# Fourteen of 22 feed-forward pairs by seven products of half size, and the gate by one activation, in a one-core layer kernel

### What is the reference?

```python
hn = rmsnorm(x, p['norm_ffn_pre']) * (1 + sc2) + sh2
gate, up = jnp.split(hn @ p['w_ffn_in'], 2, axis=-1)
gate, ffn_new = causal_dwconv(gate, ffn_ctx, p['ffn_conv_w'], p['ffn_conv_b'])   # width 3 over positions
f = (jax.nn.silu(gate) * up) @ p['w_ffn_out']
x = x + g2 * rmsnorm(f, p['norm_ffn_post'])
```

### What does the change do?

Pairs 0 to 5, 20 and 21 are computed as before. For the pairs 6 to 19 the two weight tiles (other half as row 1, gate as row 2; two halves of the contraction each) and the tokens (two halves of the contraction, two halves of the columns) are taken as 2 x 2 blocks, and the product is formed by seven block products, each 4 steps of three matmuls over 272 columns, with sums of weight blocks (S1 to S4, new for every pair) and sums of token blocks (N1, N2, T3, T4, made once). The partial sums are passed on inside PSUM: ScalarE copies a bank into another, or into `u2`, VectorE writes one difference into PSUM, and the next product accumulates on top. In these pairs the low parts of the weights are made by VectorE instead of GpSimd, on ScalarE the first tap is added, and the high and low parts of the results are made after all fourteen pairs. In all pairs ScalarE computes x sigmoid(x) in one activation, in place of the tanh and VectorE's multiplication; the taps are no longer halved beforehand.

The diff, cut to its core:

```diff
@@ -1541,7 +1541,10 @@
 
             O0 = len(src)
             F0, Z0, END = O0 + KB, O0 + KB + 2 * FT, O0 + KB + 3 * FT
-            src += ([i["w_out"][n] for n in range(KB)] + [i["w_ffn_in"][n] for n in range(2 * FT)] +
+            SF, SP = 6, 14
+            S0T, S1T = F0 + 2 * SF, F0 + 2 * (SF + SP)
+            src += ([i["w_out"][n] for n in range(KB)] +
+                    [i["w_ffn_in"][n ^ 1 if 2 * SF <= n < 2 * (SF + SP) else n] for n in range(2 * FT)] +
                     [i["w_ffn_out"][n] for n in range(FT)])
...
+            with ExitStack() as ms:
+                wide_lo = sb(ms, "wide_lo", [P, FT - KB, TW], F32R)
+            wide32 = sb(st, "wide32", [P, FT - KB, TW])
             with ExitStack() as ms:
...
+                def sums_of(j, part):
+
+                    n = 2 * j + part
+                    t = wide_hi[:, 2 * n:2 * n + 2, :] if n < 7 else hp_hi[:, KB - 2:KB, :]
+                    return t.rearrange("p a b -> p (a b)")
+
+                N1, N2, T3, T4 = range(4)
+                whole = wide32[:, FT - 2 * KB:, :]
...
+                def gated32(f):
+
+                    if f < SF:
+                        return sl[f % 2][:]
+                    return wide32[:, f - KB if f >= KB else FT - 2 * KB + f, :]
...
+
+                def half_slot(item, p, bufs):
+
+                    pos, part = PLACE[item] if item != "S4" else ((2, 0), (3, 1))[p % 2]
+                    return bufs[SLOTS[pos]][:, HK * part:HK * (part + 1), :]
+
+                stage = {"S1": tmp[1], "S2": tmp[2], "S3": th, "S4": sb(ms, "s4", [P, HC])}
...
+                def tile_of(row, p):
+
+                    return S0T + 2 * p + (row == 2)
+
+                def raw_of(item, p):
+                    row, col = int(item[1]), int(item[2])
+                    return raw_w[w.raw_slot(tile_of(row, p))][:, HC * (col - 1):HC * col]
+
+                def banks(p):
+
+                    return range(4 * (p % 2), 4 * (p % 2) + 4)
...
+                        w.split_lo(pool, F0 + 8)
+                        last_columns(2)
+                        w.split_lo(pool, F0 + 9)
...
+                        last_columns(5)
+                        pool.wait_ge(w.lo_done, tile_count(2, SP - 1))
+                        for n in range(S1T, S1T + 3):
+                            w.split_lo(pool, n)
+                        last_columns(SF + SP)
...
 
                         def round_hi(f):
                             act.wait_ge(ff_s, f + 1)
-                            act.activation(wide(f, 0), sl[f % 2][:], ACT.Copy).then_inc(fhi_s, 1)
...
+                        def gate_of(f):
+                            act.wait_ge(fcv_s, f + 1)
+                            if 2 <= f < SF + 2:
+                                act.wait_ge(flo_s, f - 1)
+                            elif f >= 2:
+                                act.wait_ge(ff_s, f - 1)
+                            for a, b in ((0, 0), (S0, GS0)):
+                                L = S if a else T
+                                ins = act.activation(sl[f % 2][:, a:a + L], cvf[f % 2][:, b:b + L], ACT.Silu)
+                            ins.then_inc(fsl_s, 1)
...
+                        def raw_hi(item, p):
...
+                                act.wait_ge(prod_s, done(1 if item == "A11" else 2, p - 1))
+                            act.activation(hi_of(item, p), raw_of(item, p), ACT.Copy).then_inc(
+                                shi_s if item == "A11" else w.hi_done, 1)
+
+                        def sum_hi(item, p):
...
+                                act.wait_ge(w.used, F0 + {"S1": 9, "S2": 10, "S3": 12}[item])
+                            else:
+                                act.wait_ge(prod_s, done({"S1": 5, "S2": 6, "S3": 7}[item], p - 1))
+                            act.activation(hi_of(item, p), sum_of(item), ACT.Copy).then_inc(shi_s, 1)
+
+                        def evict_right(p):
+
+                            f, x = SF + p, banks(p)[0]
+                            act.wait_ge(prod_s, done(7, p))
...
+                            r = fr[f % 2][:, LEAD:]
+                            act.activation(fst[:, f, :].rearrange("p (a b) -> p a b", a=2),
+                                           psum[:, x, HW - 2 * S:HW].rearrange("p (a b) -> p a b", a=2)[:, :, S - 2:S], ACT.Copy,
+                                           scale=-1.0).then_inc(last_s, 1)
+                            act.activation(r[:, HW:T], psum[:, x, 0:T - HW], ACT.Copy, scale=-1.0)
+                            act.activation(r[:, GS0:GW], psum[:, x, T - HW:HW], ACT.Copy, scale=-1.0).then_inc(fe_s, 1)
+
+                        def first_tap(p):
+                            f = SF + p
+                            r = fr[f % 2]
+                            act.activation(r[:, LEAD + GS0 - 2:LEAD + GS0], fpar[:, f, 4:6], ACT.Copy).then_inc(ctx_s, 1)
+                            act.wait_ge(ctx_s, p + 1)
+                            act.wait_ge(fe_s, f + 1)
+                            act.wait_ge(c21_s, p + 1)
+                            act.activation(cvf[f % 2][:], r[:, 2:2 + GW], ACT.Identity, bias=fpar[:, f, 3:4],
+                                           scale=fpar[:, f, 0:1]).then_inc(tap_s, 1)
+
+                        def copy_p1(p):
+                            x, y, _, _ = banks(p)
+                            act.wait_ge(prod_s, done(1, p))
+                            act.wait_ge(ff_s, SF + p - 1)
+                            act.activation(psum[:, y, 0:HW], psum[:, x, 0:HW], ACT.Copy).then_inc(t1_s, 1)
+
+                        def copy_u2(p):
+                            act.wait_ge(prod_s, done(6, p))
+                            if p >= 2:
+                                act.wait_ge(d_s, p - 1)
+                            act.activation(u2[p % 2], psum[:, banks(p)[0], 0:HW], ACT.Copy).then_inc(u2_s, 1)
+
+                        def copy_u4(p):
+                            x, _, u, _ = banks(p)
+                            act.wait_ge(prod_s, done(5, p))
+                            act.activation(psum[:, u, 0:HW], psum[:, x, 0:HW], ACT.Copy).then_inc(u4_s, 1)
...
+                        for p in range(SP):
+                            more = p + 1 < SP
+                            if p >= 1:
+                                evict_right(p - 1)
+                            sum_hi("S2", p)
+                            sum_hi("S1", p)
+                            copy_p1(p)
+                            if more:
+                                raw_hi("A11", p + 1)
+                            sum_hi("S3", p)
+                            raw_hi("A22", p)
+                            if p == 1:
+                                round_hi(SF - 1)
+                            if p >= 1:
+                                first_tap(p - 1)
+                            copy_u2(p)
+                            if more:
+                                raw_hi("A12", p + 1)
+                            gate_of(SF + p - 1)
+                            copy_u4(p)
+                            sum_hi("S4", p)
...
                         dve.wait_ge(in_s, 16)
 
-                        link(dve, dve.tensor_scalar(fpar[:, :, 0:4], fpar[:, :, 0:4], 0.5, None, ALU.mult))
-
...
+                        def restore(q):
+
+                            tiles = slice(2 * q, 2 * q + 2)
+                            dve.tensor_tensor(whole[:, tiles, :], hq_hi[:, tiles, :].bitcast(F32), hq_lo[:, tiles, :].bitcast(F32),
+                                              ALU.add).then_inc(tadd_s, 1)
...
+                        def column_sums():
+                            n1, n2, t3, t4 = (block4(sums32(j)) for j in range(4))
+                            dve.wait_ge(tadd_s, 4)
+                            dve.tensor_tensor(n1, quarter(0, 0), quarter(0, 1), ALU.subtract).then_inc(tadd_s, 1)
+                            dve.wait_ge(tadd_s, 5)
+                            dve.scalar_tensor_tensor(out=n2, in0=n1, scalar=-1.0, in1=quarter(1, 1), op0=ALU.mult,
+                                                     op1=ALU.subtract).then_inc(tadd_s, 1)
+                            dve.tensor_tensor(t3, quarter(1, 1), quarter(0, 1), ALU.subtract).then_inc(tadd_s, 1)
+                            dve.wait_ge(tadd_s, 7)
+                            dve.scalar_tensor_tensor(out=t4, in0=n2, scalar=-1.0, in1=quarter(1, 0), op0=ALU.mult,
+                                                     op1=ALU.subtract).then_inc(tadd_s, 1)
+
+                        def lo(item, p):
...
+                                dve.wait_ge(shi_s, hi_count(item, p))
+                            whole_ = raw_of(item, p) if item[0] == "A" else sum_of(item)
+                            dve.tensor_tensor(lo_of(item, p), whole_, hi_of(item, p).bitcast(F32), ALU.subtract).then_inc(
+                                w.lo_done if item == "A22" else slo_s, 1)
+
+                        def add_s1(p):
+                            wait_raw(dve, 2, p)
...
```

(260 more changed lines are left out.)

196 lines of the change are left out of this document (148 added, 48 removed).

### What does the profiler show before the change?

How to read it: one execution, slowest core, us unless ns; L and a number is a source line. 1 busy time by engine, 2 the same in 40 slices (tenths; PEclk the granted TensorE clock), 3 DMA queues, 4 the chain that set the end, 5 groups by cost and what they waited for, 6 DMA issues and landing times. The chain is left out here.

```text
span 1356.2 us, 24868 instructions
## 1 busy us (share of the span) xinstructions
PE 1290.5 (95%) x10169; PEld 1220.6 (90%) x10169; DVE 794.5 (59%) x1368; ACT 524.8 (39%) x1019; POOL 520.7 (38%) x317
## 2 busy tenths in 40 slices
PE   3889999999999999999999999999899999999996
PEld 2789889999999999898989999877899999999996
DVE  4465257889879899884881003377655555531224
ACT  5323444545545445453642122452333333312221
POOL 0133233233233333332854434542455544425341
PEclk8999989999999999998999999999999999999998
DMA  9287343342434333434423232661232223314211
GB/s 378 82 281 247 105 146 97 112 122 95 124 118 123 118 121 104 118 95 173 148 92 94 79 94 78 241 242 50 65 94 80 92 83 90 94 49 117 87 47 66
DMA packets 78193, 164.11 MB, mean 121 GB/s; under 512 B 29600, under 2 KB 45632, under 8 KB 73712
## 3 DMA queue, kind: packets, MB, share of 16 engines
q1 hardware_dynamic: 78080, 162.52, 37.9%
HBM read 146.95 MB, written 16.01 MB: 120 GB/s over the span
## 5 line engine op out<-in xcount | busy, mean ns | idle before, releaser
L182 POOL TENSOR_TENSOR w_lo<-raw_w,w_hi 128x1024 fp32r<-128x1024 f32 x130 | 323.5, 2489 | 487.8 <-ACT w_hi L176 487.8
L203 PE MATMUL psum<-hp_hi,w_hi 128*128 128x256 f32 (+1 forms) x1236 | 376.8, 305 | 11.9 <-POOL w_lo L182 4.2
L203 PE MATMUL psum<-hp_lo,w_hi 128*128 128x256 f32 (+1 forms) x1236 | 361.1, 292 | 0.0
L203 PE MATMUL psum<-hp_hi,w_lo 128*128 128x256 f32 (+1 forms) x1236 | 360.9, 292 | 0.0
L203 PEld LDWEIGHTS psum<-hp_hi,w_hi 128*128 128x128 f32 x1236 | 238.1, 193 | 23.5 <-issue 14.0
L203 PEld LDWEIGHTS psum<-hp_lo,w_hi 128*128 128x128 f32 x1236 | 238.2, 193 | 0.9
L203 PEld LDWEIGHTS psum<-hp_hi,w_lo 128*128 128x128 f32 x1236 | 237.8, 192 | 0.0
L176 ACT ACTIVATE w_hi<-raw_w 128x1024 fp32r<-128x1024 f32 x132 | 139.5, 1057 | 228.9 <-PE psum L203 189.1
L203 PE MATMUL psum<-hq_hi,w_hi 128*128 128x272 f32 (+1 forms) x448 | 131.0, 292 | 3.3 <-DVE mrg L1759 3.2
L203 PE MATMUL psum<-hq_hi,w_lo 128*128 128x272 f32 (+1 forms) x448 | 129.5, 289 | 0.0
L203 PE MATMUL psum<-hq_lo,w_hi 128*128 128x272 f32 (+1 forms) x448 | 129.3, 289 | 0.0
(11 more groups left out here) (333 smaller groups left out, 2840.1 us busy)
## 6 DMA issues: line engine op xcount, KB each, us to landing
raw_w<-in_w_grp SPq DMA_DIRECT2D x58, 512.0 KB, 3.7
raw_w<-in_w_ffn_in SPq DMA_DIRECT2D x44, 512.0 KB, 3.6
raw_w<-in_w_ffn_out SPq DMA_DIRECT2D x22, 512.0 KB, 3.6
acs_b<-mem_acs SPq DMA_DIRECT2D x8, 1096.0 KB, 5.6
ada<-in_w_ada SPq DMA_DIRECT2D x8, 1024.0 KB, 16.0
ada_g<-in_w_ada SPq DMA_DIRECT2D x8, 1024.0 KB, 7.3
raw_w<-in_w_ssm SPq DMA_DIRECT2D x16, 512.0 KB, 3.6
ada_o<-in_w_ada SPq DMA_DIRECT2D x8, 1024.0 KB, 8.0
```

The source lines that it names most:

```text
L182: eng.tensor_tensor(flat(w_lo[self.hl_slot(n)]), raw_w[self.raw_slot(n)][:], flat(w_hi[self.hl_slot(n)]).bitcast(F32), ALU.subtract).then_ ...
L203: mm = pe.matmul(psum[:, 2 * s + h, 0:b - a], w, x[:, a:b], start=first and j == 0, stop=last and j == 2)
```

### What were the times without the change?

| | |
|---|---|
| device time, median of 3 runs | 1352.85 us (1352.07 to 1355.22) |
| device time of the profiled execution | 1358.06 us |
| span of the profiled execution | 1356.2 us |
| TensorE busy | 1290.5 us (95%), 10169 matmuls |
| VectorE busy | 794.5 us (59%) |
| ScalarE busy | 524.8 us (39%) |
| GpSimd busy | 520.7 us (38%) |
| chain that ended last | TensorE 8%, of it the helper line of the matmuls 7%; VectorE 1% |

### Did it help?

Faster: a run takes 1.3% less time than it did.

| | before | after |
|---|---|---|
| device time, median | 1354.03 us (1352.07 to 1355.42, 4 runs) | 1337.98 us (1331.89 to 1338.31, 4 runs) |
| profiled execution: device time, span | 1358.06 us, 1356.2 us | 1337.87 us, 1335.8 us |
| matmuls | 10169 | 10001 |

The ratio is 0.9872, 95% interval 0.984 to 0.9904: the change makes the kernel 13 to 22 us faster, 16 us by the medians. 168 matmuls fewer are 14 pairs times 12.

The account below looks back on a forecast made before the run. The prediction took VectorE to bound the changed pairs at 11.0 us instead of TensorE's 12.0 us: 14 us gained, less 2 us for entering and leaving, net 12 us. Predicted 1341 us, range 1332 to 1354 us.

Parts of the forecast that it names:

- The saved matmuls, 14 x 1.5 = 21 us: Fourteen pairs: 84 matmuls of 125 ns instead of 96, 10.5 us a pair instead of 12.0 us, alone giving back 21 us.
- So VectorE, not TensorE, sets the pace, and with handshakes I take 11.0 us: Fourteen pairs: VectorE, splitting weights too, needs 10.8 us a pair, 11.0 us with handshakes, so 14 us are gained.
- VectorE as the limit right behind TensorE: Follow-up expectation with 9 more matmuls a pair left out: if VectorE limits next, pairs come 9.9 us apart, about 1330 us.
- I take 2 us: Entering and leaving the fourteen pairs: token sums on VectorE and the last pair's gate before TensorE goes on cost 2 us.
- ScalarE at some 8 us a pair: Fourteen pairs: ScalarE, by its 661 ns for 544 columns, stays at some 8 us a pair.
- GpSimd's pass gone from beside the taps: Fourteen pairs: GpSimd's 2.39 us pass, beside which a tap took 2.89 us instead of 0.79 us, no longer runs there.
- The way to the other side: Fourteen pairs: in-order ScalarE and VectorE queues leave TensorE waiting 1.6 us more, 12.6 us a pair, about 1363 us; slower 0.13.

### Why was the prediction right, and where it was not?

The forecast was 1341 us, 12 us less than before; the measurement is 1338 us, ratio 0.9872 (0.984 to 0.9904). The main cause is the one that was forecast: 12 of 96 matmuls fall away in each of fourteen pairs, in a stretch in which TensorE runs without a gap. It takes 10.5 us for a pair after the change and took 12.0 us before, 125 ns a matmul both times; that is 21.0 us. With one product run twice, so that 96 matmuls were back and all else stayed, the kernel took 1354.8 us, 1.0015 of the kernel before.

- The saved matmuls, 14 x 1.5 = 21 us: right. The stage from the third pair to the output product became 19.8 us shorter, in one trace of each kernel.
- "So VectorE, not TensorE, sets the pace, and with handshakes I take 11.0 us": this step was wrong. VectorE's load was estimated at 10.8 us a pair by adding up the durations of its operations, and each of those durations was right (0.68 us for 512 columns, 0.79 us for a tap; in the trace they add up to 10.9 us). But operations that don't read each other's results overlap by 0.08 us: low parts and sums start 0.60 us apart. So VectorE was busy for 9.83 us of 10.5 us, and TensorE set the pace, without a gap in the windows. With the old gate arithmetic put back, which loads VectorE to 20.67 of 21.00 us, the pairs still came 10.5 us apart. The forecast gain of 14 us in the pairs should have been 21 us. The overlap could be seen in the trace of before, in the timeline of VectorE in one direct pair:

```profile
1090.59 2.89 DVE L2322 SCALAR_TENSOR_TENSOR cvf<-fr,fpar,cvf 128x548 f32<-128x548 f32 x1
1093.40 0.71 DVE L2313 TENSOR_TENSOR wide_lo<-fs,wide_hi 128x544 fp32r<-128x544 f32 x1
```

The second starts at 1093.40 us, the first ends at 1093.48 us. The Trainium skill, Vector Engine (DVE) Microarchitecture Reference, section 5.2 on measured stream behaviour, gives 1.0417 ns a column and about 75 ns an instruction for instructions back to back, measured there on 32-bit integers; an estimate from it for 512 columns is 0.61 us. The 0.60 us from start to start here agrees with it, while 0.68 us is the recorded length of one instruction.

- VectorE as the limit right behind TensorE: not decided. With 9 more matmuls a pair left out, the pairs came 9.82 us apart instead of the 9.4 us of the matmuls, VectorE was busy for 98%, and TensorE had gaps in each pair. But what ended most of these gaps was a copy by ScalarE that stands late in its queue, and VectorE's low part was ready within 0.1 us of it.
- "I take 2 us" for entering and leaving: too small, and the cost lies at the entry alone. Four new stops of TensorE cost 3.7 us with the slower matmuls behind them; leaving cost nothing. Not foreseen was that TensorE needs less time around the first pair's gated result. In the kernel before it waited 2.5 us for it, and the new activation alone shortened that wait by 1.1 us. The rest is the granted clock: it fell to 0.50 once in each of the two traces, behind this wait before the change and behind an earlier one after it, and cost about 1.6 us each time. In the trace after the change the slower TensorE then needed no wait for the gated result at all; with one product run twice, where the clock had stayed at 1.00, it waited 1.4 us.
- The activation in place of tanh and a multiplication: the forecast gave it no term of its own. It is worth nothing in the direct pairs, where VectorE is idle half the time; the new activation alone brought the kernel before to 0.9985 of its time (0.9965 to 1.0005), not separable from no change. With tanh put back into the changed kernel the time was 1341.7 us against 1338.0 us, and the stage 7.4 us longer. The loss came at the entry, where VectorE makes the sums of the tokens, and not in the pairs.
- ScalarE at some 8 us a pair: 6.9 us busy, for the same reason as VectorE, and without effect. GpSimd's pass gone from beside the taps: right, 0.79 us for the last tap instead of 2.89 us. No run left that pass on GpSimd beside the seven products, so what moving it is worth by itself is not shown.
- The way to the other side, queues that wait on each other and leave TensorE idle for 1.6 us a pair: it did not happen. Six of the seven products of a pair need a copy or a difference that ScalarE or VectorE makes, but one or more other products stand between, and the steady windows show no gap.

So the gain of the pairs was taken 7 us too small, the gain around the first gated result was not counted, and the new stops were taken 1 to 2 us too small: 12 us forecast against 19.8 us in the stage of the two traces and 16 us by the medians. That the forecast total lies near the measured one is in part luck: the step that named VectorE as the limit was wrong, and its error was small enough to stay inside the range.

### What carries over to other kernels?

Where an engine runs without a gap, what counts is the number of its instructions times their distance, and work may be moved to the others as long as they stay below it. Estimate their load by the distance from start to start of independent operations, not by the sum of durations, which here was 10% too high and turned the limit round. Then look at the stretch where the new work is prepared: it was there, not in the steady part, that the margin of VectorE was used up.

### What did the runs show that was not expected?

- VectorE at 98% (20.67 of 21.00 us) did not slow TensorE down at all. The queues are in order and wait on each other several times a pair, and still the windows show no gap of TensorE.
- A stop can cost more than its length, but does not each time. Behind the stop of 3.18 us in the kernel with tanh put back, the granted clock was 0.55 from 1010 to 1016 us (the lower level, 1.2 GHz, for most of it, and 2.4 GHz for the rest); matmuls came 0.23 us apart instead of 0.125 us, and the stage lost about 2.5 us more. Behind the first stop of 2.4 us, which all six kernels have, the clock was at 0.50 in the traces of the changed kernel and of the one with tanh put back, and at 1.00 in the other four. Why it fell in some executions and not in others no run shows. Behind the stops of 0.4 to 1.0 us of the changed kernel it stayed at 1.00.
- The profiled executions of the six kernels reached the third pair at 952.5 to 958.2 us, and 19 runs of the kernel before lay between 1347.6 and 1359.3 us. Much of this goes with the mean granted clock of a run: the kernel before took 1358.4 and 1359.3 us at 0.977 and 1347.6 to 1349.7 us at 0.986. The changed kernel took 1337.9 us at 0.977 and 1331.9 us at 0.983, where the kernel before took 1350.6 and 1353.5 us. Between runs of equal clock the change brought 17 to 22 us, around the 19.8 us of the stage; the 16 us of the medians mix clocks. An effect of one to three microseconds is read from the stage, with its clock, and not from the total.
- ScalarE copied 272 columns from one PSUM bank into another in 0.38 us, and matmuls went on accumulating on the copy.
